# Streaming encoder layer on 8 cores: first tiles loaded in halves and multiplied block by block, two log gates left unsplit, own products three key tiles behind

### What is the reference?

```python
SEQ, D_MODEL, CHUNK, GLA_GATE_TAU, D_FF = 1024, 1024, 64, 16.0, 4096
def gla_group(q, k, v, g_lr, w_gate, b_gate):
    log_a = jax.nn.log_sigmoid(g_lr @ w_gate + b_gate) / GLA_GATE_TAU
    bcum = jnp.cumsum(to_chunks(log_a, ...), axis=3)          # decays within a chunk
    ...                                                       # intra-chunk attention
    contrib = einsum('bhnjk,bhnjv->bhnkv', kc * exp(b_last - bcum), vc)
    s_prev = carry_states(exp(b_last), contrib)               # state of all chunks before
    inter = einsum('bhnik,bhnkv->bhniv', qc * exp(bcum), s_prev)
    return intra + inter
def parallel_mixer(xn, w_in, ...):
    gq, gk, gv, glr, gg, rq, rk, rv, rg = jnp.split(xn @ w_in, ...)
    o_gla = rmsnorm(gla_group(gq, gk, gv, glr, ...)) * silu(gg)
    o_ret = group_norm(retention_group(rq, rk, rv, cos, sin)) * silu(rg)
    return concatenate([o_gla, o_ret]) @ w_out
h = x + parallel_mixer(rmsnorm(x), ...)
h = h + cross_attention(rmsnorm(h), rmsnorm(mem), ...)        # 4 heads, 256 memory rows
h = h + square(relu(rmsnorm(h) @ w1)) @ w2
out = rmsnorm(h)
```

### Which lines change?

The first two tiles come in halves (a new input `first_in`), and the key weights in loads of 1, 1, 2, 2 and 2 blocks, laid out so that each load is contiguous. TensorE multiplies block 0 of tile 0, block 0 of tile 1, block 1 of tile 0 and so on, after 18 and then 4 products of ones (before: 18, 12 and 1). Loads, splits and the gates of tiles 0 to 2 get a new order. For tiles 3 and 4 the exponents are formed from the unsplit logarithms in full float32 with two products; the splits of those logarithms are gone. `U_LAG` goes from 2 to 3. The own tile, scaled by the gain, is rounded on VectorE and no longer on ScalarE, and later. In the turned stage the leftover own products, the last gate and the last exponents change places.

The diff, cut:

```diff
-U_LAG = 2
+U_LAG = 3
+WHOLE_LOGS = (3, 4)
...
-KEY_LOADS = ((0, 2), (2, 4), (4, 6), (6, 8))
-KEYS_AHEAD = 4
-ONES_FIRST, ONES_BEHIND_OWN = 18, 12
-ONES_BEFORE = {2: 1}
+KEY_LOADS = ((0, 1), (1, 2), (2, 4), (4, 6), (6, 8))
+ONES_FIRST, ONES_BEHIND_OWN = 18, 4
+LOGS, SUMS = slice(0, GK_COLS), slice(GK_COLS, 2 * GK_COLS)
...
         sp.dma_start(xr_raw[:, n - 1, :], xr_in[n - 1, :, :]).then_inc(xr_loaded[n - 1], 16)
-    sp.dma_start(own_x[:, :], xt_in[0, :, :]).then_inc(own_loaded, 16)
-    for i, (lo, hi) in enumerate(KEY_LOADS):
-        sp.dma_start(w_raw[:, lo * KEY_COLS:hi * KEY_COLS], wk_in[:, lo * KEY_COLS:hi * KEY_COLS]).then_inc(wk_loaded[i], 16)
-        if hi == KEYS_AHEAD:
-            load_xt(1)
+    def load_keys(i):
+        lo, hi = KEY_LOADS[i]
+        cols = (hi - lo) * KEY_COLS
+        sp.dma_start(w_raw[:, lo * KEY_COLS:hi * KEY_COLS],
+                     wk_in[P * lo * KEY_COLS:P * hi * KEY_COLS].rearrange("(p c) -> p c", c=cols)).then_inc(wk_loaded[i], 16)
+    def load_half(n, i, loaded):
+        sp.dma_start(xt_slot(n)[0][:, HALVES[i]], first_in[n, i, :, :]).then_inc(loaded, 16)
+    load_half(0, 0, own_loaded)
+    load_keys(0)
+    load_half(1, 0, xt_loaded[0])
+    load_keys(1)
+    load_keys(2)
+    load_half(0, 1, own_reloaded)
+    load_half(1, 1, second_half_loaded)
+    load_keys(3)
+    load_keys(4)
+    load_xt(2)
     sp.dma_start(h[:, :], x_in).then_inc(h_loaded, 16)
-    sp.dma_start(consts[:, :], consts_in[:, 0:C_TABLES]).then_inc(consts_loaded, 16)
+    sp.dma_start(consts[:, :], consts_in[:, 0:C_TABLES]).then_inc(h_loaded, 16)
     sp.dma_start(wg_raw[0:GATE_ROWS, :], wg_in).then_inc(wg_loaded, 16)
-    for n in range(2, XT_SLOTS + 1):
-        load_xt(n)
-        load_rows(n - 1)
-    sp.dma_start(rope_t[:, :, :, :], rope_in).then_inc(rope_loaded, 16)
+    load_rows(1)
+    load_xt(3)
+    load_rows(2)
     sp.wait_ge(k_done, 1)
     sp.dma_start(own_x[:, :], xt_in[0, :, :]).then_inc(own_reloaded, 16)
+    sp.dma_start(rope_t[:, :, :, :], rope_in).then_inc(own_loaded, 16)
     sp.dma_start(tables[:, 0:C_DM - C_TABLES], consts_in[:, C_TABLES:C_DM]).then_inc(tables_loaded, 16)
...
     def own_hi_of(i):
-        act.wait_ge(own_loaded, 16)
+        act.wait_ge(own_reloaded if i else own_loaded, 16)
         copy(a0_hi[:, HALVES[i]], own_x[:, HALVES[i]]).then_inc(xt_hi_ready if i else tile_half_hi, 1)
-    def halves_hi_of(n):
-        act.wait_ge(xt_loaded[n - 1], 16)
+    def half_hi_of(n, i):
+        act.wait_ge(second_half_loaded if n == 1 and i else xt_loaded[n - 1], 16)
         raw, hi, _ = xt_slot(n)
-        copy(hi[:, HALVES[0]], raw[:, HALVES[0]]).then_inc(tile_half_hi, 1)
-        copy(hi[:, HALVES[1]], raw[:, HALVES[1]]).then_inc(xt_hi_ready, 1)
-    def scaled_hi():
-        act.wait_ge(own_scaled, 1)
-        copy(a0_hi[:, :], own_x[:, :]).then_inc(scaled_hi_ready, 1)
+        copy(hi[:, HALVES[i]], raw[:, HALVES[i]]).then_inc(xt_hi_ready if i else tile_half_hi, 1)
+    def key_hi_of(i):
+        act.wait_ge(gains_loaded, 16)
+        act.wait_ge(wk_loaded[i], 16)
+        for kt in range(*KEY_LOADS[i]):
+            copy(key_part(w_hi, kt), key_part(w_raw, kt), gains[:, G_MIX + kt:G_MIX + kt + 1]).then_inc(wk_hi_ready, 1)
     def xt_hi_of(n):
...
-    for i in range(2):
-        own_hi_of(i)
-    for i, (lo, hi) in enumerate(KEY_LOADS):
-        act.wait_ge(gains_loaded, 16)
-        act.wait_ge(wk_loaded[i], 16)
-        for kt in range(lo, hi):
-            copy(key_part(w_hi, kt), key_part(w_raw, kt), gains[:, G_MIX + kt:G_MIX + kt + 1]).then_inc(wk_hi_ready, 1)
-        if hi == KEYS_AHEAD:
-            halves_hi_of(1)
-    act.wait_ge(h_loaded, 16)
-    act.wait_ge(consts_loaded, 16)
+    own_hi_of(0)
+    key_hi_of(0)
+    half_hi_of(1, 0)
+    key_hi_of(1)
+    key_hi_of(2)
+    own_hi_of(1)
+    half_hi_of(1, 1)
+    key_hi_of(3)
+    key_hi_of(4)
+    half_hi_of(2, 0)
+    half_hi_of(2, 1)
+    act.wait_ge(h_loaded, 32)
     chain.done(A.activation(gate[:, :], h[:, :], ACT.Square, accum_out=stat[:, 0:1]))
...
         copy(dst, ps[:, PROJ_BANK, :], rstd[:, 0:1]).then_inc(proj_ready, 1)
-    for n in range(2):
-        if n:
-            gate_ln(0)
-        glr_of(n)
-        halves_hi_of(n + 2)
-        row_norm(n + 1)
+    glr_of(0)
+    row_norm(1)
+    gate_ln(0)
+    glr_of(1)
+    half_hi_of(3, 0)
+    half_hi_of(3, 1)
     gate_ln(1)
+    row_norm(2)
+    key_decay(1)
     glr_of(2)
-    scaled_hi()
-    key_decay(1)
     xt_hi_of(4)
     row_norm(3)
     gate_ln(2)
-    split_to(3)
+    glr_of(3)
     for n in range(3, TILES):
         k2_hi_of(n - 2)
-        glr_of(n)
+        if n == TILES - 1:
+            xf_hi_of(1)
+        if n > 3:
+            glr_of(n)
         if n == U_Q + U_LAG + 1:
             project(0, q_own[:, :])
-        if n == TILES - 1:
-            project(1, gate[:, 0:512])
         key_decay(n - 1)
...
             row_norm(n + 1)
-        if n == TILES - 1:
-            xf_hi_of(1)
         if n < TILES - 1:
             gate_ln(n)
-        split_to(min(n + 1, U_VG))
+        split_to(n)
     k2_hi_of(TILES - 2)
+    project(1, gate[:, 0:512])
+    split_to(U_VG)
+    gate_ln(TILES - 1)
     xf_hi_of(2)
-    gate_ln(TILES - 1)
     key_decay(TILES - 1)
...
             .then_inc(xt_lo_ready if i else tile_half_lo, 1)
-    def halves_lo_of(n):
-        for i in range(2):
-            dve.wait_ge(*((xt_hi_ready, n + 1) if i else (tile_half_hi, n + 1)))
-            raw, hi, lo = (x[:, HALVES[i]] for x in xt_slot(n))
-            V.tensor_tensor(lo, raw, hi.bitcast(F32), ALU.subtract).then_inc(xt_lo_ready if i else tile_half_lo, 1)
+    def half_lo_of(n, i):
+        dve.wait_ge(xt_hi_ready if i else tile_half_hi, n + 1)
+        raw, hi, lo = (x[:, HALVES[i]] for x in xt_slot(n))
+        V.tensor_tensor(lo, raw, hi.bitcast(F32), ALU.subtract).then_inc(xt_lo_ready if i else tile_half_lo, 1)
+    def key_lo_of(i):
+        dve.wait_ge(gains_loaded, 16)
+        for kt in range(*KEY_LOADS[i]):
+            dve.wait_ge(wk_hi_ready, kt + 1)
+            V.scalar_tensor_tensor(key_part(w_lo, kt), key_part(w_raw, kt), gains[:, G_MIX + kt:G_MIX + kt + 1],
+                                   key_part(w_hi, kt).bitcast(F32), ALU.mult, ALU.subtract).then_inc(wk_lo_ready, 1)
     def scale_own():
-        dve.wait_ge(own_reloaded, 16)
+        dve.wait_ge(own_reloaded, 32)
         dve.wait_ge(k_done, 1)
...
             .then_inc(own_scaled, 1)
-    def scaled_lo():
+    def split_own():
+        dve.wait_ge(own_scaled, 1)
+        V.tensor_copy(a0_hi[:, :], own_x[:, :]).then_inc(scaled_hi_ready, 1)
         dve.wait_ge(scaled_hi_ready, 1)
...
         dve.wait_ge(ln_ready, n + 1)
+        if n - 2 in WHOLE_LOGS:
+            dve.wait_ge(e_done, n - 2)
         V.scalar_tensor_tensor(la_of(n) if n else la_own[:, :], ps[:, GATE_BANK, 0:GK_COLS], 0.0, ln_t[:, n % 2, :],
                                ALU.min, ALU.subtract).then_inc(la_ready, 1)
-    def split_logs(n):
+    def split_logs(n, c=None):
+        if n in WHOLE_LOGS:
+            return
+        logs = c != SUMS
         if n > 2:
             dve.wait_ge(e_done, n - 1)
             dve.wait_ge(la_sum_ready, n - 2)
+        if logs:
+            dve.wait_ge(la_ready, n + 1)
+        if c is None:
+            c = slice(GK_COLS if n == 1 else 0, GK_COLS if n == 2 else 2 * GK_COLS)
+        src = la[:, 0 if n == 1 else n % 2, c]
+        chain.done(V.tensor_copy(la_parts[:, 0, c], src))
+        last = V.tensor_tensor(la_parts[:, 1, c], src, la_parts[:, 0, c].bitcast(F32), ALU.subtract)
+        if logs:
+            last.then_inc(la_split, 1)
+        else:
+            chain.done(last)
+    def gate_sum(n):
         dve.wait_ge(la_ready, n + 1)
-        c = slice(GK_COLS if n == 1 else 0, GK_COLS if n == 2 else 2 * GK_COLS)
-        chain.done(V.tensor_copy(la_parts[:, 0, c], la[:, 0 if n == 1 else n % 2, c]))
-        V.tensor_tensor(la_parts[:, 1, c], la[:, 0 if n == 1 else n % 2, c], la_parts[:, 0, c].bitcast(F32),
-                        ALU.subtract).then_inc(la_split, 1)
-    def gate_sum(n):
+        if n > 2:
+            dve.wait_ge(la_sum_ready, n - 2)
+        if n - 1 in WHOLE_LOGS:
+            dve.wait_ge(e_done, n - 1)
         V.tensor_tensor(la[:, (n + 1) % 2, GK_COLS:2 * GK_COLS], la[:, n % 2, GK_COLS:2 * GK_COLS], la_of(n), ALU.add)\
...
             .then_inc(k_used, 1)
-    for i in range(2):
-        own_lo_of(i)
-    for kt in range(KT):
-        dve.wait_ge(gains_loaded, 16)
-        dve.wait_ge(wk_hi_ready, kt + 1)
-        V.scalar_tensor_tensor(key_part(w_lo, kt), key_part(w_raw, kt), gains[:, G_MIX + kt:G_MIX + kt + 1],
-                               key_part(w_hi, kt).bitcast(F32), ALU.mult, ALU.subtract).then_inc(wk_lo_ready, 1)
-        if kt == HALF_KT - 1:
-            halves_lo_of(1)
+    own_lo_of(0)
+    key_lo_of(0)
+    half_lo_of(1, 0)
+    key_lo_of(1)
+    key_lo_of(2)
+    own_lo_of(1)
+    half_lo_of(1, 1)
+    key_lo_of(3)
```

(143 more changed lines are left out.)

### Where does the old version spend its time?

One profiled execution on the slowest core, in us unless ns is written; L12 is line 12 of the kernel. 1 busy time (PEld: TensorE's weight loads), 2 busy tenths in 40 slices (PEclk: granted clock), 3 DMA queues, 4 the chain that ended last, 5 costly groups with the idle time before them and its releaser, 6 DMA issues.

```text
span 337.0 us, 4923 instructions; the slowest of 8 cores (335.4 to 337.0 us)
## 1 busy us (share of the span) xinstructions
PE 328.3 (97%) x1902; PEld 285.4 (85%) x1902; DVE 266.4 (79%) x329; ACT 233.7 (69%) x338; POOL 9.7 (3%) x11
## 2 busy tenths in 40 slices
PE   8999999999999999999999999999999999999993
PEld 8999989997788888899998888877788888888883
DVE  0568999998879873997898675887988997897754
ACT  2588987776378645547785495657689977797713
POOL 0000000000000017200000000000000000000000
PEclk9999999999999999999999999999999999999998
DMA  7999993249520011649799959929999999999401
GB/s 168 309 335 321 344 344 123 112 166 288 194 102 1 3 53 73 225 158 305 241 333 316 327 218 299 351 99 305 323 350 338 341 347 347 348 342 348 165 1 62
DMA packets 13383, 79.43 MB, mean 236 GB/s; under 512 B 1616, under 2 KB 2096, under 8 KB 5296
## 3 DMA queue, kind: packets, MB, share of 16 engines
q1 hardware_dynamic: 13072, 78.90, 69.5%
q10 hardware_dynamic: 288, 0.22, 0.2%
HBM read 78.59 MB, written 0.52 MB: 235 GB/s over the span
## 4 chain that ended last, share of the span: by engine, by line
PE 88%; DVE 4%; DMA 3%; ACT 3%; issue 2%; SPq 0%; DVEq 0%; ACTq 0%
PE ps L1527 26%; PE ps L1529 26%; PE ps L1528 25%; PE ps L1713 3%; DMA w_raw<-wk_in 3%; PE ps L1745 2%; DVE w_parts L1068 1%; PE ps L1561 1%; ACT w_parts L642 1%; PE ps L1564 1%; PE ps L1753 1%; PE ps L1775 1%; PE ps L1766 0%; PE ps L1591 0%; DVE xt_raw_lo L1100 0%
## 5 line engine op out<-in xcount | busy, mean ns | idle before, releaser
L642 ACT ACTIVATE w_parts<-w_raw 128x2048 fp32r<-128x2048 f32 x40 | 75.6, 1907 | 0.1
L1068 DVE TENSOR_TENSOR w_parts<-w_raw,w_parts 128x2048 fp32r<-128x2048 f32 x24 | 54.7, 2286 | 6.5 <-ACT w_parts L642 6.4
L1527 PE MATMUL ps<-w_parts,a_hi 128*128 128x512 f32 (+1 forms) x132 | 51.6, 391 | 0.4 <-DVE w_parts L1068 0.2
L1528 PE MATMUL ps<-w_parts,a_hi 128*128 128x512 f32 x120 | 46.8, 390 | 0.0
L642 ACT ACTIVATE w_hi<-w_raw 128x2048 fp32r<-128x2048 f32 x22 | 41.6, 1910 | 1.4 <-DMA w_raw<-w_in 1.4
L1528 PE MATMUL ps<-w_raw_lo,a_hi 128*128 128x512 f32 (+1 forms) x100 | 38.1, 381 | 0.0
L1527 PE MATMUL ps<-w_hi,a_hi 128*128 128x512 f32 x88 | 35.0, 398 | 0.2
L1068 DVE TENSOR_TENSOR w_raw_lo<-w_raw,w_parts 128x2048 fp32r<-128x2048 f32 x15 | 33.8, 2283 | 1.3 <-ACT w_parts L642 1.3
L1527 PE MATMUL ps<-w_parts,xt_hi 128*128 128x272 f32 x112 | 32.5, 290 | 0.8 <-DVE xt_raw_lo L1100 0.8
L1529 PE MATMUL ps<-w_parts,xt_raw_lo 128*128 128x272 f32 x112 | 31.9, 285 | 0.0
L1528 PE MATMUL ps<-w_parts,xt_hi 128*128 128x272 f32 x112 | 31.8, 284 | 0.0
(11 more groups left out here) (236 smaller groups left out, 738.2 us busy)
## 6 DMA issues: line engine op xcount, KB each, us to landing
w_raw<-w_in SPq DMA_DIRECT2D x62, 1024.0 KB, 12.1
xt_raw<-xt_in SPq DMA_DIRECT2D x7, 512.0 KB, 7.8
xr_raw<-xr_in SPq DMA_DIRECT2D x7, 512.0 KB, 8.6
w_raw<-wk_in SPq DMA_DIRECT2D x4, 528.0 KB, 11.3
own_x<-xt_in SPq DMA_DIRECT2D x2, 512.0 KB, 6.3
mem_raw<-mem_in SPq DMA_DIRECT2D x1, 1024.0 KB, 5.8
h<-x_in SPq DMA_DIRECT2D x1, 512.0 KB, 12.1
gfin<-gfin_in SPq DMA_DIRECT2D x1, 512.0 KB, 22.3
```

The costliest lines, as they stand in the source:

```text
L642: return A.activation(dst, src, ACT.Copy, scale=scale)
L1068: V.tensor_tensor(lo_of(u), raw_of(u), hi_of(u).bitcast(F32), ALU.subtract).then_inc(w_lo_ready, 1)
L1527: T.matmul(dst, a_hi, b_hi, start=start, stop=False)
L1528: T.matmul(dst, a_hi, b_lo, start=False, stop=False)
```

### How long did it take before?

| what | value |
|---|---|
| time, median of 3 runs | 339.09 us (338.86 to 339.36) |
| profiled execution, its own time | 338.87 us |
| its span on the slowest core | 337.0 us (cores 335.4 to 337.0) |
| TensorE matmul busy | 328.3 us (97%) |
| VectorE busy | 266.4 us (79%) |
| ScalarE busy | 233.7 us (69%) |
| TensorE on the chain that ended last | 88% |
| granted TensorE clock, by core | 0.995 to 0.999 of full speed |

### What happened to the run time?

The kernel now needs 3.8% more time.

The changed kernel takes 352.46 us (351.53 to 352.86), the kernel before 339.29 us in the same comparison: ratio 1.0377, interval 1.0358 to 1.0396. Forecast were 337.3 us (335.7 to 339.7) and a gain; it is 13.2 us slower. In some executions the cores of one die run some per cent longer at a lower granted clock; times and ratios here leave these out.

The account below looks back on a forecast made before the run. TensorE was taken as the bound where the change acts. 339.1 - 2.0 (earlier start) - 0.8 (wait removed) + 1.0 (unsplit exponents) = 337.3 us, range 335.7 to 339.7.

Parts of the forecast that it names:

- The step that failed: Around the 0.8 us wait behind a key tile's low part: lagging own products takes weight splits off VectorE, 0.8 us gained.
- the turned stage's order: In the turned stage: the change only swaps order, with no term in the sum.
- The start: First key block: halved transfers let real products start at about 9.2 us in place of 11.18, 2.0 us gained.
- no long stall: Alternating blocks of tiles 0 and 1: a pair takes TensorE about 1.4 us, ScalarE needs 0.67 us per block's high part.
- the key stage hands a gain on: Key stage: its gain reaches the end, since TensorE is busy 60.00 of 60 us from 140 to 200 us.
- The unsplit logarithms: Exponents of two tiles: full float32 products cost TensorE 0.5 us more for each tile, 1.0 us lost.
- The strongest other way: From 40 to 60 us: VectorE also rounds the own tile and becomes the bound, 340.3 us; slower given 0.15.
- The 1.1 us for the rounding: In the strongest other way: rounding the own tile, taken over by nearly full VectorE, costs about 1.1 us.

### Why was the prediction wrong?

**The main cause.** The projections of the own tile (own products) were moved from two to three key tiles behind, and so out of a place where TensorE had to bridge time. VectorE makes the low part of tile 5 at the end of a list that begins with the copy of the gate at 40.7 us and lasts until 46 to 47 us, in both kernels. Before, the first own products and exponents (43.18 to 46.64 us) stood in that time and 0.8 us of waiting was left; now TensorE waits 4.02 us there. Undoing the lag, with the splits that hang on it (the own tile split early again, among them), took the changed kernel from 1.038 to 1.002 of the time before, 12.2 of the 13.2 us. Put by itself into the kernel before, with its weight splits and its turned stage, the lag cost 6.8 us. Three things stand behind these on the slowest core: a wait of 3.85 us ahead of tile 5, a granted clock of 0.50 behind it, and a wait of 2.03 us in the turned stage, where the order was changed with the lag. How much of the 6.8 us that order is, no run isolates.

**The step that failed.** The prediction took the lag for relief: VectorE was busy 18.95 of 20 us around the 0.8 us wait, so a weight split less in that stretch should have removed it, 0.8 us gained. The work that left TensorE had no term in the sum. The wait became 4.02 us in place of nothing, and its parts are in the two traces: 0.83 us as before, 3.46 of own products and exponents gone, 0.95 because tile 4 ended earlier (42.23 us, before 43.18), less 1.22 because the low part came earlier (46.11 us, before 47.33). The weight split had hardly any part in the last one. VectorE's list starts at 40.69 us without it and at 40.75 with it, since VectorE now idles 2.13 us for TensorE's turn of the gate; TensorE started that turn at 40.03 us in the kernel before and at 40.38 in the changed one, so the split can have held the list up by some 0.4 us at most (an estimate from these starts). The 1.2 us come from two splits of logarithms (0.43 and 0.69 us) that the unsplit exponents took off the list. So the step read an engine's busy share as what its work costs. What set the time in the changed kernel was the order: a turn on TensorE, then a fixed list on VectorE, then the next tile. The wait that was to be removed was the visible end of a longer one that the own products covered.

**The rest of the loss.** In tile 5 the changed kernel turns the gate behind six key blocks, not two, and splits the own tile last on the list behind that turn. VectorE then idles 4.85 us for the turn and TensorE 5.88 us for the own low part: they take turns. With the own tile split one tile earlier, where VectorE was idle anyway, the kernel took 1.019 of the time before, 6.2 us less than the change; with the turns and exponents of tiles 3 to 5 at their old places 1.032, 1.8 us less; with both 1.017, 7.1 us less. What remains (5.7 us by the ratio) is near the 6.8 us of the lag alone. The prediction spoke of the turned stage's order only, put it at nothing and did not trace the new places of turn and split. In the turned stage TensorE waits 1.08 us for split logarithms on the slowest core of the changed kernel, and on four of its eight cores not at all.

**The clock.** The sum took the full clock for granted. Behind each of the two long waits the trace grants 0.50 of it, from 46.25 to about 51.6 us and again from 61.71 to about 65.2 us. Of the Trainium skill, the page "TensorE: Matmul & The Clock Gate", section "Loop structure matters more than you think", says that whether matmuls stay at the fast clock is decided by the loop nest, and that long waits between them let it drop; this trace agrees (0.50 behind waits of 4.02 and 5.88 us). Half of these 8.9 us, 4.4 us, is the estimate of what the lower clock cost. With products of ones in both waits the clock stayed at 1.00 through the key stage and TensorE was 4.3 us ahead at the turned stage. There the slowest core waited 2.1 us in place of 1.1 and its clock fell again, and the kernel took 1.030 of the time before, 2.6 us less than the change. What the clock cost is inside the sum above and not beside it.

**The start.** The prediction had products begin near 9.2 us, 2.0 us earlier than before. Right in its size: they begin at 8.88 us, not 11.18, and no long stall follows in the first two tiles. Wrong in that the gain would be handed on. After tile 3 the changed kernel was 3.0 us ahead (the load that waits for that tile is issued at 33.65 us, before at 36.64), and then it met what had not become earlier. The load of tile 4 is issued at 22.27 us, before at 24.06, and yet ScalarE starts on the tile at 32.59 us, when the load lands, where it started at 32.32 us before. The DMA engines were busy for a share of 0.95 or more in every stretch from 16 to 36 us in both kernels; that this is why the load landed no earlier is likely, but not shown by a run. TensorE then waits 1.31 us ahead of tile 4. Without the lag, the new start and all the rest of the change came to 1.002 of the time before. With split logarithms and turns at their old places as well it was 1.007, with waits of 1.17 and 1.83 us for split logarithms. That the key stage hands a gain on was read from the stretch behind it, from 140 to 200 us, where TensorE is full; it says nothing of tiles 2 to 5, which lie between.

**The unsplit logarithms.** The prediction charged 1.0 us for forming the exponents of two tiles from unsplit logarithms. At the full clock the two float32 products start 0.43 us apart (66.19 and 66.62 us), so two take about 0.87 us; four split ones take about 0.46 us (two records in 0.23 us, 56.36 to 56.59 us in the kernel before). That is 0.4 us more for a tile and 0.8 in all. What they save on VectorE, the 1.2 us of its list named above, was left out of the sum, and no run isolates its worth.

**The strongest other way** was VectorE becoming the bound by rounding the own tile, with 340.3 us. Its terms on record (339.1 and 1.0 us) give 340.1. The 1.1 us for the rounding was the price on ScalarE (1.05 us) and stood in no row; VectorE took 0.68 us. The sign was right, a wait of 1.31 us ahead of tile 4 did take part of the earlier start back, and the rounding lies on the list ahead of the own low part, 0.7 us of the 5.88. But VectorE was not full: from 40 to 60 us its busy time fell from 18.95 to 14.07 us, and it idled for TensorE's turns.

### What carries over to other kernels?

Before moving an engine's work elsewhere, look what the other engines make while it runs. Work that ends just before a short wait can cover a long one, and the price of moving it is the covered wait, not the visible one. Where two engines feed each other in a ring (here turn, gate, low part, next tile), the places of the hand-overs set the period, and a busy share of 95% does not say what taking work off that engine gains. A gain at the start is kept only if nothing between it and the full stretch has a date of its own.

### What did the runs show of the hardware?

The price of a wait on TensorE is more than its length. Behind waits of 4.02 and 5.88 us in the changed kernel the granted clock was 0.50 for some 5.3 and 3.5 us, and behind one of 3.85 us, with the lag alone in the kernel before, for 3.57 us and more. Shorter waits differ. Those of 1.31 and 1.08 us in the changed kernel were followed by a clock of 1.00. With the new start but lag two, split logarithms and the old places, two waits of 1.17 and 1.83 us some 8 us apart were followed by 0.72 from 40 to 45 us. With products of ones in the long waits, a later wait of 2.1 us was followed by 0.75 from 95 to 100 us. Filling the two long waits held the clock at 1.00 from 40 to 80 us and brought TensorE forward by 4.3 us there, near the 4.4 us that half of the slow stretches comes to; the time of the slowest core fell by 2.6 us only, because of that later wait.
